# Index scores of a sparse-attention layer: two of four heads summed by VectorE in place of TensorE

## The chip, the cores and the metric

The kernel runs on the eight cores of one Trainium2 chip. The eight cores run one program, two cores for each of the four sequences of the batch; every second tile of 128 queries is a core's own. The metric is the time of the slowest core on the device, in microseconds (us). Engines are named as in the profile: PE is TensorE, ACT is ScalarE, DVE is VectorE, POOL is GpSimd, SP is the queue that issues most transfers.

## The reference, cut to what matters

One decoder layer: a normalised input is projected, group A does native sparse attention (compressed blocks, selected blocks, a sliding window), group B does sparse attention with an indexer, and both are gated and projected back. The change lies in the indexer. For each query it scores every key with four small heads, and keeps 256 keys:

```python
logits = jnp.einsum('bthd,bsd->bths', qi_b, ki) * (IDX_DIM ** -0.5)
score = jnp.einsum('bths,bth->bts', jax.nn.relu(logits), wi_b).astype(jnp.float32)
score = jnp.where(key_pos[None, None, :] <= t[None, :, None], score, NEG)
_, idx = lax.top_k(score, topk)
```

The weights `wi` may have either sign. The kernel multiplies the query of a head by the magnitude of its weight ahead of the relu, so that behind the relu only a sign of plus or minus one is left for each query and head.

## The kernel before, in words

A first part projects keys and values for all 4096 positions. The main part, from about 300 us on, goes over 16 blocks of 128 queries. Block i has `2*i + 2` tiles of keys and runs as steps in a fixed list, `STEPS`: the attention over indexed keys ("dsa"), that over selected blocks ("sel"), and the next block's compressed and window steps ("cmp", "win"). A step is: TensorE makes scores of 128 keys against 512 query columns for two key heads into one of two PSUM buffers `PP`; ScalarE takes the exp into `ET`; TensorE multiplies by the values ("pv"). TensorE makes the scores two turns ahead, and it can start a turn's scores only when the ScalarE instruction two turns back has emptied the buffer.

The index scores of the next block j = i + 1 are mixed into the steps of block i, as turns of their own in the list `TURNS`. A chunk is 512 keys (the last one of an even block 256). For a chunk there are two turns, one for each pair of heads: TensorE makes the products of two heads into `PP`, and ScalarE writes the relu of both into one of four buffers `RR`, used in turn, so that a pair's buffer is used again two chunks later. Chunk 0 comes at the last window step, chunks 1 and 2 behind the first dsa step, then two chunks for each step. The ScalarE instructions of two chunks and a step are thus: four relus, one exp.

From block 6 on (`SUMS_FROM`) TensorE sums the four heads: in `sum_heads` it multiplies each relu by a diagonal matrix of that head's signs, four matmuls that accumulate in a bank of `FF` (two banks in turn, shared with projections and transposes), plus one for the mask at either end. Blocks 1 to 5 let VectorE do four scaled additions for each chunk.

VectorE's order is written out by hand: for block i, add the output projection of block i - 2 to the residual (`residual`, two halves, each waits for TensorE), factors, selection of blocks (`select`), local factors, and then `index_scores(i + 1)`, which copies each chunk's sum from `FF` to `SC`. Behind it come `bracket`, eleven passes of a bisection over `SC` (`search_pass`, line 1420), and the mask `negd` that block i + 1's dsa steps need (`mask_keys`). GpSimd normalises and rotates queries and mixes outputs; before it mixes it waits in `sums_done` for the last chunk of `SC`. The signs that the diagonal matrices hold lie in `wmag[:, 1, :]`, written by GpSimd for each block.

ScalarE's relu of pair m waits for whoever reads the buffer of pair m - 4. Where that is a summed chunk, the wait is for the TensorE sum:

```python
if m >= 4 and PAIRS[m - 4][0] >= SUMS_FROM:
    e.wait_ge(p_sum, SUM[PAIRS[m - 4][0:2]] + 1)
```

All matmuls of `mm` appear in the profile as line 694, all ScalarE operations as line 1002, most VectorE ones under helper lines (1219 addition, 1223 and 1224 scalar operations, 1227 scaled addition), the copy of a sum as line 1365.

Of the kernel before, what the change touches and what calls it, by code (L numbers as in the profile page):

```python
# [10 lines left out]
ALU = mybir.AluOpType  # L11
# [22 lines left out]
def nkeys(i):  # L34
    return (2 * i + 2) * 128


def nchunks(i):
    return (nkeys(i) + 511) // 512
# [42 lines left out]

LATE_READS_FROM = 5
SUMS_FROM = 6

# [43 lines left out]
for i_ in range(NQ):  # L131
# [5 lines left out]
    if nxt_:  # L137
        for ch_ in range(nchunks(i_ + 1)):
            at_ = d0 + 1 + ch_ if ch_ < 2 or i_ >= SELECT_LATE_FROM else d0 + 4 + ch_
            if i_ + 1 >= SUMS_FROM:  # L140
                at_ = d0 - 1 if ch_ == 0 else d0 + 1 + (ch_ - 1) // 2
# [38 lines left out]
TURN = {}  # L180
# [9 lines left out]
SUM = {}  # L190
for t_, turn_ in enumerate(TURNS):
    if turn_[0] == "idx" and turn_[1] >= SUMS_FROM and turn_[3] == 1:
        SUM_AT.setdefault(max(t_ + 1, TURN[FIRST["dsa", turn_[1] - 1]]), []).append(turn_[1:3])
# [56 lines left out]
PAIR = {}  # L250
# [3 lines left out]
PAIRS = list(PAIR)  # L254


def build():
# [29 lines left out]
    with ExitStack() as es:  # L287
        def sbuf(stack, name, shape, dt=F32):
            return stack.enter_context(nc.sbuf_tensor("s_" + name, list(shape), dt))

        def psum(name, shape, dt=F32):
            return es.enter_context(nc.psum_tensor("p_" + name, list(shape), dt))

        def sem(name):
            return es.enter_context(nc.semaphore(name))
# [15 lines left out]
        FF = psum("ff", [128, 2, 512])  # L311
# [75 lines left out]
        with ExitStack() as es2:  # L387
            SC = sbuf(es2, "SC", [128, S_LEN])
            junk8 = sbuf(es2, "junk8", [128, S_LEN], U8)
            RR = [sbuf(es2, "RR%d" % k, [128, 2, 512], BF16)[:] for k in range(2)]  # L390
# [9 lines left out]
            signs = sbuf(es2, "signs", [128, 4, 128], BF16)  # L400
            wmag = sbuf(es2, "wmag", [128, 2, 4])
# [45 lines left out]
        p_sc = sem("p_sc")  # L447
        p_sum = sem("p_sum")
        v_F = sem("v_F")
        p_pv = sem("p_pv")  # L450

        a_sq = sem("a_sq")
# [12 lines left out]
        a_exp = sem("a_exp")  # L465
# [29 lines left out]
        g_qi = sem("g_qi")  # L495
# [65 lines left out]

        def sums_done(e, j):
            if j >= SUMS_FROM:
                e.wait_ge(v_F, SUM[j, nchunks(j) - 1] + 1)
            else:
                e.wait_ge(v_S, 2 * j)

# [124 lines left out]
        def _(e):  # L692
            def mm(out, lhsT, rhs, start, stop):
                return e.matmul(out, lhsT=lhsT, rhs=rhs, start=start, stop=stop, skip_group_check=True)  # L694
# [108 lines left out]
            def bank_free(key):  # L803

                for before in BEFORE[key]:
                    if before[0] == "sum":
                        e.wait_ge(v_F, SUM[before[1:]] + 1)
                    elif before[0] == "out":
                        e.wait_ge(v_out, 2 * before[1] + before[2] + 1)
                    else:  # L810
                        e.wait_ge(a_F, READ[before])
# [39 lines left out]
            def sum_heads(j, ch):  # L851

                n = nkeys(j)
                w = min(512, n - ch * 512)
                first, last = ch == 0, ch * 512 + w == n
                bank_free(("sum", j, ch))
                for pair in range(2):
                    e.wait_ge(a_exp, TURN[j, ch, pair] + 1)
                    m_ = PAIR[j, ch, pair]
                    for h in range(2):  # L860
                        m = mm(FF[:, ch % 2, 0:w], signs[:, 2 * pair + h, :], RR[m_ % 4][:, h, 0:w],
                               pair == 0 and h == 0, pair == 1 and h == 1 and not first and not last)
                if first:
                    m = mm(FF[:, ch % 2, 0:128], ident, mab[:, 0:128], False, not last)
                if last:
                    m = mm(FF[:, ch % 2, w - 128:w], ident, mab[:, 128:256], False, True)
                m.then_inc(p_sum, 1)
# [132 lines left out]
        def _(e):  # L1000
            def act(out, in_, func, **kw):
                return e.activation(out=out, in_=in_, func=func, **kw)  # L1002
# [95 lines left out]
            def x_front(j):  # L1098
                e.wait_ge(d_x2, 16 * (j + 1))
                if j >= 1:  # L1100
                    e.wait_ge(p_F, JOB["xT", j - 1, 0] + 1)
                if j > TANH_FROM:
                    e.wait_ge(v_z, j - TANH_FROM)
                act(xn_b, xt[:], AF.Square, accum_out=st_b[:, 0:1]).then_inc(a_x2, 1)

            def read_out_job(key):
# [15 lines left out]
                elif kind == "qi":  # L1122
                    if j >= 2:
                        e.wait_ge(g_qi, j - 1)
                    if j >= 3:
                        if j - 2 < SUMS_FROM:
                            e.wait_ge(v_R, 2 * (PAIR[j - 2, nchunks(j - 2) - 1, 1] + 1))
# [21 lines left out]
            def read_out_pieces(pieces):  # L1149
                for kind, j, w, part in pieces:  # L1150
                    if kind == "z":
                        if (w, part) == (1, LAST):
                            read_out_job((kind, j, 0))
                    elif kind != "out" and part == LAST:
                        read_out_job((kind, j, w))

            def evict(kind, i):

                e.wait_ge(p_pv, END[kind, i])
                if i >= 1:  # L1160
                    if kind in ("cmp", "win"):
                        e.wait_ge(g_A, i)
                    elif i >= 2 or kind == "sel":
                        e.wait_ge(g_mix, i - (kind == "dsa"))
                act(OA[kind][i % len(OA[kind])][:], OO[:, :, 0:4 * WIDTH[kind]], AF.Copy).then_inc(a_ev, 1)
# [21 lines left out]
            for t, turn in enumerate(TURNS):  # L1187
                e.wait_ge(p_sc, t + 1)
                if turn[0] == "idx":
                    m, j = PAIR[turn[1:]], turn[1]  # L1190
                    n = min(512, nkeys(j) - turn[2] * 512)
                    if m % 4 >= 2:
                        e.wait_ge(v_negd, j)
                    if m >= 4 and PAIRS[m - 4][0] >= SUMS_FROM:
                        e.wait_ge(p_sum, SUM[PAIRS[m - 4][0:2]] + 1)
                    elif m >= 4:
                        e.wait_ge(v_R, 2 * (m - 3))
                    act(RR[m % 4][:, :, 0:n], PP[t % 2][:, :, 0:n], AF.Relu).then_inc(a_exp, 1)
                    continue
                s = turn[1]  # L1200
                kind, i, kt = STEPS[s]
                if s >= 3:
                    e.wait_ge(p_pv, s - 2)
                act(ET[s % 3][:], PP[t % 2][:], AF.Exp, scale=0.125).then_inc(a_exp, 1)
                if s == FIRST[kind, i] and s >= 1:
                    evict(*STEPS[s - 1][0:2])
                read_out_pieces(READS.get(s, ()))
                if s in X_FRONT:
                    x_front(X_FRONT[s])
# [5 lines left out]
        def _(e):  # L1215
            done = Count()

            def tt(out, in0, in1, op):
                return e.tensor_tensor(out=out, in0=in0, in1=in1, op=op)  # L1219
# [6 lines left out]
            def stt(out, in0, scalar, in1, op0, op1):  # L1226
                return e.scalar_tensor_tensor(out=out, in0=in0, scalar=scalar, in1=in1, op0=op0, op1=op1)
# [129 lines left out]
            def index_scores(j):  # L1357

                n = nkeys(j)
                for ch in range(nchunks(j)):  # L1360
                    w = min(512, n - ch * 512)
                    scs = SC[:, ch * 512:ch * 512 + w]
                    if j >= SUMS_FROM:
                        e.wait_ge(p_sum, SUM[j, ch] + 1)
                        e.tensor_copy(out=scs, in_=FF[:, ch % 2, 0:w]).then_inc(v_F, 1)  # L1365
                        continue
                    for h in range(4):
                        m = PAIR[j, ch, h // 2]
                        rr = RR[m % 4][:, h % 2, 0:w]
                        e.wait_ge(a_exp, TURN[j, ch, h // 2] + 1)  # L1370
                        if h == 0:
                            ts(scs, rr, wi[j % 2][:, 0:1], None, ALU.mult).then_inc(v_R, 1)
                        else:
                            e.wait_ge(v_R, 2 * m + h % 2)
                            stt(scs, rr, wi[j % 2][:, h:h + 1], scs, ALU.mult, ALU.add).then_inc(v_R, 1)
                if j >= SUMS_FROM:
                    return
                e.wait_ge(v_R, 2 * (PAIR[j, nchunks(j) - 1, 1] + 1))
                tt(SC[:, 0:128], SC[:, 0:128], mab[:, 0:128], ALU.add).then_inc(v_S, 1)
                tt(SC[:, n - 128:n], SC[:, n - 128:n], mab[:, 128:256], ALU.add).then_inc(v_S, 1)  # L1380

            def bracket(j):
# [3 lines left out]


                sums_done(e, j)
                blocks = nkeys(j) // 256
                if blocks == 2:  # L1390
# [428 lines left out]
```

## Time and profile before

| | |
|---|---|
| Median of 3 runs (lowest to highest) | 1475.63 us (1474.11 to 1485.95) |
| Profiled execution | 1473.77 us |
| its span, slowest core (2) | 1472.2 us |
| spans of the other cores | 1465.6 to 1470.3 us |
| PE busy | 1180.6 us, 80% |
| ACT busy | 1119.7 us, 76% |
| DVE busy | 1012.7 us, 69% |
| POOL busy | 747.1 us, 51% |

The span goes from the first to the last instruction of a core; the execution's own time has 1.6 us around it. Busy shares are means over stages that differ: in the first 300 us transfers and GpSimd matter, later TensorE and ScalarE alternate. A busy TensorE is not one at its peak.

### The profile page before, as it was taken

What the parts mean: (1) busy time and instruction counts of PE and PEld (TensorE: products, weight loads), DVE (VectorE), ACT (ScalarE), POOL (GpSimd) and SP (SyncE); (2) the same over time, 40 slices, a digit from 0 to 9 for tenths busy, and PEclk for the clock granted to TensorE, in tenths of its full rate; (3) what the DMA queues carried; (4) which work ended last, traced back from release to release, by engine and by line L of the source; (5) the groups of instructions that cost most, each with busy time, mean ns of one, the idle gap of its engine ahead of it and who ended that gap; (6) DMA issues with size and microseconds to landing.
All of it is one profiled execution on the core that took longest, in us unless ns stands there. A gap on an engine that the chain in (4) does not pass through costs nothing.

```text
span 1472.2 us, 35699 instructions; the slowest of 8 cores (1465.6 to 1472.2 us)
## 1 busy us (share of the span) xinstructions
PE 1180.6 (80%) x10984; PEld 611.8 (42%) x10984; DVE 1012.7 (69%) x1695; ACT 1119.7 (76%) x1434; POOL 747.1 (51%) x904
## 2 busy tenths in 40 slices
PE   2776666776678777888989898988989889898895
PEld 1444444532333333434444444443434434445453
DVE  1667666347768888878777778795968859769500
ACT  2777774465567767788888889888898988889794
POOL 2468765677777757757455455453606236020201
PEclk9999998877888999999999999999999999999898
DMA  7566653420011011010010100001010010000001
GB/s 223 163 178 168 184 164 109 112 63 20 20 49 48 2 49 34 2 49 18 33 35 15 45 6 32 19 18 33 2 48 2 17 33 2 33 2 2 30 2 44
DMA packets 37619, 77.56 MB, mean 53 GB/s; under 512 B 6848, under 2 KB 16064, under 8 KB 37056
## 3 DMA queue, kind: packets, MB, share of 16 engines
q1 hardware_dynamic: 37440, 75.27, 17.3%
q8 instruction: 100, 1.64, 0.5%
q14 instruction: 79, 0.65, 0.2%
HBM read 66.87 MB, written 8.39 MB: 51 GB/s over the span
## 4 chain that ended last, share of the span: by engine, by line
PE 44%; ACT 16%; DVE 13%; issue 12%; POOL 8%; DMA 5%; ACTq 0%; SPq 0%; DVEq 0%; POOLq 0%
PE p_pp L694 23%; PE p_ff L694 12%; PE p_oo L694 7%; ACT s_ET L1002 7%; DVE s_junk L1420 5%; DMA s_wst<-wQ 3%; ACT s_RR L1002 2%; POOL s_ktmpb L1586 2%; ACT s_xhb L1002 2%; POOL s_ktmp2a L1565 2%; DMA s_xta<-x_all 2%; POOL s_wQb L1558 1%; DVE s_kbufa L1219 1%; PE p_ff L697 1%; DVE s_krota L1219 1%
## 5 line engine op out<-in xcount | busy, mean ns | idle before, releaser
L1002 ACT ACTIVATE s_ET<-p_pp 128x1024 bf16<-128x1024 f32 x644 | 645.3, 1028 | 113.8 <-PE p_pp L694 99.8
L1420 DVE TENSOR_SCALAR_CACHE_REDUCE s_junk<-s_SC,s_thr 128x512 uint8<-128x512 f32 (+14 forms) x165 | 429.6, 2604 | 18.0 <-DVE s_thr L1224 0.6
L694 PEld LDWEIGHTS p_oo<-s_Vaug,s_ET 128*128 128x128 bf16 x4960 | 231.0, 99 | 171.6 <-issue 58.7
L694 PE MATMUL p_oo<-s_Vaug,s_ET 128*128 128x65 bf16 x4960 | 259.2, 196 | 14.5 <-ACT s_OcmpA L1002 9.5
L1586 POOL TENSOR_TENSOR s_OselA<-s_OselA,s_cfB 128x512 f32<-128x512 f32 x16 | 16.7, 1042 | 359.4 <-DVE s_SC L1365 204.3
L694 PE MATMUL p_ff<-s_wQb,s_xhb 128*128 128x512 bf16 (+1 forms) x640 | 163.8, 371 | 30.5 <-ACT s_xhb L1002 19.4
L694 PE MATMUL p_pp<-s_QMT,s_KT 128*128 128x512 bf16 x544 | 165.3, 386 | 26.3 <-ACT s_ET L1002 18.1
L694 PE MATMUL p_pp<-s_i,s_negd 128*128 128x512 bf16 x544 | 171.4, 398 | 0.0
L694 PE MATMUL p_pp<-s_QdT,s_KT 64*128 64x512 bf16 x544 | 110.0, 399 | 12.7 <-ACT s_RR L1002 4.0
L1219 DVE TENSOR_TENSOR s_xr<-p_ff,s_xr 128x512 f32<-128x512 f32 x32 | 21.9, 688 | 129.8 <-PE p_ff L694 129.8
L1224 DVE TENSOR_SCALAR s_thr<-s_thr,s_widths 128x1 f32<-128x1 f32 x330 | 80.5, 244 | 36.3 <-DVE s_thr L1224 0.5
L1365 DVE COPY s_SC<-p_ff 128x512 f32<-128x512 f32 (+1 forms) x60 | 39.3, 668 | 75.6 <-PE p_ff L694 75.5
L1586 POOL TENSOR_TENSOR s_ktmpb<-s_ktmpb 128x256 f32<-128x256 f32 (+2 forms) x192 | 70.4, 367 | 27.6 <-POOL s_ktmpb L1586 0.2
L694 PE MATMUL p_pp<-s_KT,s_QiT 64*128 64x512 bf16 (+1 forms) x284 | 55.4, 381 | 34.5 <-ACT s_ET L1002 16.9
L694 PE MATMUL p_pp<-s_wKb,s_hTa 128*128 128x448 bf16 (+1 forms) x384 | 81.0, 365 | 0.0
L694 PE MATMUL p_ff<-s_wOb,s_mixT 128*128 128x512 bf16 x256 | 79.3, 411 | 1.4 <-ACT s_mixT L1002 1.4
L1564 POOL TENSOR_TENSOR s_ktmp2a<-s_kbufa,s_csa 128x256 f32<-128x256 f32 x32 | 37.8, 1181 | 74.4 <-DVE s_kbufa L1219 74.4
L694 PEld LDWEIGHTS p_ff<-s_wQb,s_xhb 128*128 128x128 bf16 x640 | 51.4, 101 | 57.6 <-issue 38.0
L694 PEld LDWEIGHTS p_pp<-s_QMT,s_KT 128*128 128x128 bf16 x544 | 42.1, 97 | 76.1 <-issue 55.0
L1002 ACT ACTIVATE s_junk<-p_pp 128x1024 bf16<-128x1024 f32 (+1 forms) x70 | 67.0, 1002 | 2.3 <-PE p_pp L694 1.5
L697 PE MATMUL p_ff<-s_i,s_krota 128*128 128x128 bf16 x160 | 14.8, 226 | 66.1 <-DVE s_KT L1277 66.1
L1002 ACT ACTIVATE s_RR<-p_pp 128x1024 bf16<-128x1024 f32 (+1 forms) x72 | 66.9, 981 | 1.1 <-PE p_pp L694 0.9
(196 smaller groups left out, 2151.8 us busy)
## 6 DMA issues: line engine op xcount, KB each, us to landing
s_xta<-x_all SPq DMA_DIRECT2D x32, 512.0 KB, 4.4
s_wst<-wQ SPq DMA_DIRECT2D x32, 291.5 KB, 4.0
s_wst<-w SPq DMA_DIRECT2D x32, 256.0 KB, 3.6
s_xt<-x_own SPq DMA_DIRECT2D x16, 512.0 KB, 3.7
s_xr<-x_own SPq DMA_DIRECT2D x16, 512.0 KB, 3.7
y<-s_xr SPq DMA_DIRECT2D x16, 512.0 KB, 2.7
s_wst<-wO SPq DMA_DIRECT2D x16, 256.0 KB, 3.0
s_csa<-cs_all SPq DMA_DIRECT2D x32, 64.0 KB, 1.8
```

The lines of the kernel that those rows point to most:

```text
L694: return e.matmul(out, lhsT=lhsT, rhs=rhs, start=start, stop=stop, skip_group_check=True)
L697: return e.transpose(out=out, in_=in_, identity=ident)
L1002: return e.activation(out=out, in_=in_, func=func, **kw)
L1219: return e.tensor_tensor(out=out, in0=in0, in1=in1, op=op)
L1224: return e.tensor_scalar(out=out, in0=in0, scalar1=s1, scalar2=s2, op0=op0, op1=op1)
L1365: e.tensor_copy(out=scs, in_=FF[:, ch % 2, 0:w]).then_inc(v_F, 1)
L1420: e.tensor_scalar(out=junk8[:, 0:n], in0=SC[:, 0:n], scalar1=thr[:, 0:1], scalar2=None, op0=ALU.is_ge, op1=ALU.add, accum_out=thr[:, 1:2]) ...
L1558: e.tensor_scalar(out=dst, in0=wst[n % 3][:, 0:w], scalar1=ngain[:, row:row + 1], scalar2=None, op0=ALU.mult).then_inc(g_cast, 1)
L1564: e.tensor_tensor(out=ktmp2[:, 0:n, 0:32], in0=kb[:, 0:n, 32:64], in1=sA, op=ALU.mult)
L1565: return e.tensor_tensor(out=ktmp2[:, 0:n, 32:64], in0=kb[:, 0:n, 0:32], in1=sB, op=ALU.mult)
L1586: return e.tensor_tensor(out=out, in0=in0, in1=in1, op=op)
```

## The change

From block 6 on, TensorE multiplies and adds only heads 0 and 1 of a chunk (with the mask at the ends), and waits for the relu of that pair alone. VectorE, in place of the copy, adds head 2 times its sign to the sum while it takes it out of PSUM (semaphore `v_F`, which frees the bank), and then head 3 times its sign in SBUF (`v_H`, the score is complete). What waited for the finished score waits for `v_H`. A relu of the second pair, whose buffer VectorE now reads, waits for `v_H` of two chunks earlier; one of the first pair waits for `p_sum` as before. The products, the relus and the diagonal matrices are as they were.

```diff
+ON_VECTOR = 2
...
         def sums_done(e, j):
             if j >= SUMS_FROM:
-                e.wait_ge(v_F, SUM[j, nchunks(j) - 1] + 1)
+                e.wait_ge(v_H, SUM[j, nchunks(j) - 1] + 1)
...
-                for pair in range(2):
+                for pair in range((5 - ON_VECTOR) // 2):
                     e.wait_ge(a_exp, TURN[j, ch, pair] + 1)
                     m_ = PAIR[j, ch, pair]
                     for h in range(2):
-                        m = mm(FF[:, ch % 2, 0:w], signs[:, 2 * pair + h, :], RR[m_ % 4][:, h, 0:w],
-                               pair == 0 and h == 0, pair == 1 and h == 1 and not first and not last)
+                        if 2 * pair + h < 4 - ON_VECTOR:
+                            m = mm(FF[:, ch % 2, 0:w], signs[:, 2 * pair + h, :], RR[m_ % 4][:, h, 0:w],
+                                   pair == 0 and h == 0, 2 * pair + h == 3 - ON_VECTOR and not first and not last)
...
                     if m >= 4 and PAIRS[m - 4][0] >= SUMS_FROM:
-                        e.wait_ge(p_sum, SUM[PAIRS[m - 4][0:2]] + 1)
+                        e.wait_ge(v_H if PAIRS[m - 4][2] else p_sum, SUM[PAIRS[m - 4][0:2]] + 1)
...
                     if j >= SUMS_FROM:
+                        e.wait_ge(g_qi, j)
                         e.wait_ge(p_sum, SUM[j, ch] + 1)
-                        e.tensor_copy(out=scs, in_=FF[:, ch % 2, 0:w]).then_inc(v_F, 1)
+                        rr = RR[PAIR[j, ch, 1] % 4]
+                        e.wait_ge(a_exp, TURN[j, ch, 1] + 1)
+                        stt(scs, rr[:, 0, 0:w], wmag[:, 1, 2:3], FF[:, ch % 2, 0:w], ALU.mult, ALU.add).then_inc(v_F, 1)
+                        e.wait_ge(v_F, SUM[j, ch] + 1)
+                        stt(scs, rr[:, 1, 0:w], wmag[:, 1, 3:4], scs, ALU.mult, ALU.add).then_inc(v_H, 1)
                         continue
```

## Rows read from the trace of the kernel before

**Rows 1.** The page, part 4: share of the chain that ended last, by engine.
```profile
PE 44%; ACT 16%; DVE 13%; issue 12%; POOL 8%; DMA 5%; ACTq 0%; SPq 0%; DVEq 0%; POOLq 0%
```

**Rows 2.** Merged chain, 1286 to 1294 us: start us, us, what.
```profile
1285.75 0.87 PE p_pp L694 x4
...
1289.62 0.14 issue
...
1290.15 0.97 PE p_ff L694 x4
1291.12 0.87 PE p_pp L694 x4
```

**Rows 3.** ACT's timeline, block 15: start, us, operation, in brackets idle before it.
```profile
1286.76 1.02 ACT L1002 ACTIVATE s_ET<-p_pp 128x1024 bf16<-128x1024 f32 x1 [0.69 <-PE p_pp L694]
...
1292.13 1.02 ACT L1002 ACTIVATE s_ET<-p_pp 128x1024 bf16<-128x1024 f32 x1 [0.69 <-PE p_pp L694]
```

**Rows 4.** DVE's timeline, from the mask of block 14 to the last sum.
```profile
1270.15 2.22 DVE L1224 TENSOR_SCALAR s_negd<-s_SC,s_thr 128x3840 bf16<-128x3840 f32 x1 [0.18 <-DVE s_thr L1219]
...
1278.11 0.69 DVE L1219 TENSOR_TENSOR s_xr<-p_ff,s_xr 128x512 f32<-128x512 f32 x1 [5.14 <-PE p_ff L694]
...
1285.64 1.29 DVE L1365 COPY s_SC<-p_ff 128x512 f32<-128x512 f32 x2
...
1302.46 0.69 DVE L1365 COPY s_SC<-p_ff 128x512 f32<-128x512 f32 x1 [3.02 <-PE p_ff L694]
```

**Rows 5.** ACT's timeline: second relu of chunk 2, blocks 6, 14 and 15 (of ten).
```profile
585.47 1.06 ACT L1002 ACTIVATE s_junk<-p_pp 128x1024 bf16<-128x1024 f32 x1
...
1187.31 1.07 ACT L1002 ACTIVATE s_junk<-p_pp 128x1024 bf16<-128x1024 f32 x1
...
1285.02 1.06 ACT L1002 ACTIVATE s_junk<-p_pp 128x1024 bf16<-128x1024 f32 x1
```

**Rows 6.** DVE's timeline: copy of chunk 0, blocks 6 and 14 (of ten).
```profile
587.28 1.29 DVE L1365 COPY s_SC<-p_ff 128x512 f32<-128x512 f32 x2
...
1187.42 0.69 DVE L1365 COPY s_SC<-p_ff 128x512 f32<-128x512 f32 x1
```

**Rows 7.** PE's timeline: first dsa matmuls of block 14, wait for block 15's selection.
```profile
1279.70 0.39 PE L694 MATMUL p_pp<-s_QdT,s_KT 64*128 64x512 bf16 x2
...
1382.14 1.01 PE L697 MATMUL p_ff<-s_i,s_QM 128*128 128x128 bf16 x8 [2.85 <-DVE s_QM L1224]
```

**Rows 8.** DVE's groups by form: count, busy us, mean ns, idle before.
```profile
L1219 DVE TENSOR_TENSOR s_xr<-p_ff,s_xr 128x512 f32<-128x512 f32 x32 | 21.9, 688 | 129.8 <-PE p_ff L694 129.8
...
L1227 DVE SCALAR_TENSOR_TENSOR s_SC<-s_junk,s_wi,s_SC 128x512 f32<-128x512 bf16 x12 | 9.0, 751 | 1.3
```

**Rows 9.** DVE's timeline: three dependent scaled additions, block 1 and block 5.
```profile
325.69 4.36 DVE L1227 SCALAR_TENSOR_TENSOR s_SC<-s_RR,s_wi,s_SC 128x512 f32<-128x512 bf16 x3
...
529.52 2.46 DVE L1227 SCALAR_TENSOR_TENSOR s_SC<-s_RR,s_wi,s_SC 128x512 f32<-128x512 bf16 x3
```

**Rows 10.** Busy time in the ten score stretches, POOL alone: the sum.
```profile
sum 119.00, POOL 1.03; mean POOL 0.10
```

**Rows 11.** Stretches and PE's timeline on cores 2 and 1; PEclk: granted clock.
```profile
1286.00:1303.00 17.00, 15.35 (x93) 5.40 (x92) 4.93 (x8) 14.24 (x16) 0.00 (x0) 1.00 0.01 3
1383.00:1388.00 5.00, 5.00 (x30) 2.05 (x29) 0.00 (x0) 3.07 (x3) 2.74 (x3) 0.50 0.01 3
752.00:756.00 4.00, 3.96 (x27) 1.93 (x28) 3.94 (x4) 2.71 (x4) 3.48 (x3) 0.66 0.36 93
...
751.70 0.27 PE L697 MATMUL p_ff<-s_i,s_qirot 128*128 128x128 bf16 x2 [1.80 <-ACT s_xt L1002]
...
823.67 0.27 PE L697 MATMUL p_ff<-s_i,s_qirot 128*128 128x128 bf16 x2 [1.91 <-ACT s_xt L1002]
...
751.51 0.27 PE L697 MATMUL p_ff<-s_i,s_qirot 128*128 128x128 bf16 x2 [1.80 <-ACT s_xt L1002]
...
821.92 0.27 PE L697 MATMUL p_ff<-s_i,s_qirot 128*128 128x128 bf16 x2 [1.91 <-ACT s_xt L1002]
```

More of the change, by code:

```diff
@@ L449, in build @@
         v_F = sem("v_F")
+        v_H = sem("v_H")
         p_pv = sem("p_pv")
```

## The prediction

> **What bounds the kernel now.** I read the chain that ended last first: TensorE has 44% of it, ScalarE 16%, VectorE 13% [rows 1]. The reader is to see that VectorE is not the spine, so work taken from TensorE is not free on VectorE only because VectorE is less busy; what decides is who waits for whom in the stretches where the index scores are made. There are ten of these, one for each block j = 6 to 15, with 60 chunks in all. I looked at that of block 15 in the merged chain and on ScalarE's timeline.
>
> There the chain runs through ScalarE's relu, then 0.14 us of issue, then the index products, the four sum matmuls (0.97 us), the four matmuls of the next attention step (0.87 us for four of the same width, so 0.217 us each), then the exp of that step [rows 2]. ScalarE goes without a gap through four relus and one exp, except for 0.69 us before each such exp, where it waits for exactly this TensorE chain [rows 3]. So in these stretches ScalarE sets the pace, and one sum of each two chunks is on the path: that of the odd chunk, because the step's matmuls stand behind it.
>
> Then VectorE. Its mask for block 14 starts at 1270.15 and takes 2.22 us; it then sits idle for 5.14 us until TensorE has finished an output projection, adds it at 1278.11, goes through selection and factors, and comes to chunk 0 of block 15 only at 1285.64 [rows 4]. That is late: the second relu of chunk 2 starts at 1285.02 [rows 5]. In the kernel before nobody minds, since this relu waits for TensorE's sum of chunk 0 alone, long past. In block 14 the two times are 1187.42 and 1187.31, in block 6 587.28 and 585.47 [rows 5, 6]; these are the smallest and the largest lead of the ten.
>
> Outside these stretches VectorE has room. The mask of block 14 is done at 1272.37, and TensorE asks for it at 1279.70 [rows 4, 7]; the masks of blocks 6 to 13 are 4 to 9 us early in the same way. Only in block 15 is there none: there TensorE stands for 2.85 us for VectorE's selection, which comes right behind the mask [rows 7].
>
> **What each part costs.** *The two matmuls taken away.* 0.43 us for each chunk of 512 (two at 0.217), 0.21 for each of the five half chunks. On the path they count where a step's exp waits behind a sum. By the order of turns that is 17 full and 5 half chunks behind the first pair of each block: 17 x 0.43 + 5 x 0.21 = 8.4 us. It fits into the 0.69 us gap, so nothing else becomes late at once. The sums of chunks 0 and 1 give nothing (below), and those of the even chunks lie beside ScalarE's relus.
>
> *The add that takes the sum out of PSUM.* An addition that reads one operand from PSUM takes 688 ns for 512 columns, the copy that goes 0.69 us, the same scaled addition from SBUF 751 ns [rows 4, 8]; ends 0.69 and 1.57 us (the next point), and I take 0.75, its own operation. The Trainium skill ("VectorE: DVE Perf Modes", section on the TRN2 errata) gives a PSUM source 62 cycles more of fixed cost than an SBUF source. By that, and the 0.96 GHz of the page, the first add would take about 0.82 us, an estimate, and the total below about 0.7 us longer; the rows of PSUM and SBUF reads show no such difference.
>
> *The second add.* It depends on the first. Three dependent ones of this kind take 2.46 us in block 5 [rows 9], so the pitch is (2.46 - 0.75) / 2 = 0.855 us. The same three took 4.36 us early on beside GpSimd. A chunk is thus 0.855 + 0.75 = 1.61 us on VectorE, in place of 0.69. The pace of the chunks is 5.37 us for two (1286.76 to 1292.13 [rows 3]), so VectorE keeps up once it has caught up.
>
> *The new wait.* This is the term that decides. The relu of a second pair overwrites a buffer that VectorE itself now reads, so it waits for the second add of two chunks earlier. For chunk 2 that is chunk 0, the first that VectorE touches. From the old copy's start: 1.61 for the two adds, 0.04 for one more wait on VectorE, 0.14 until ScalarE goes on (the issue time of rows 2) = 1.79 us. For block 15 the relu then starts at 1285.64 + 1.79 = 1287.43 and not at 1285.02: 2.4 us late. For block 6 it is 3.6, for block 14 1.9; for blocks 6 to 15 in order 3.6, 2.8, 2.5, 2.4, 2.1, 2.1, 2.4, 2.1, 1.9, 2.4, together 24.3 us. Queued behind this relu on ScalarE are the exp of the running step and all later relus; TensorE's next index products wait for the relu's PSUM bank, so it stands too. What it hides: the 0.69 us gap before the exp of that step (0.48 in one block), 6.7 us in ten. Left over: 24.3 - 6.7 = 17.6 us. Later relus don't wait again: that of chunk 3 needs chunk 1, which VectorE ends some 3.3 us after its start, while the relu comes three ScalarE operations of some 0.94 us ((5.37 - 0.69) / 5) behind the late one, at about 4.6; the others have about 0.6 us to spare by the same count.
>
> *The end.* In block 15 the search starts behind the last chunk: two adds and a wait for one copy, 1.65 - 0.69 = 0.95 us later, all of it on the path there [rows 7].
>
> *Who else waits.* GpSimd's mixing now waits for the second add too, about 1 us later; it has waited for VectorE up to then anyway, and is busy for 1.03 us of the 119 us of the ten stretches [rows 10]. The wait for the query's signs was met before the relus could run. The bank is free after the first add, in time for the sum two chunks later.
>
> *The clock.* In each stall TensorE has nothing for 2.0 to 3.6 us (block 15: from 1286.62 less 0.43, where the step's matmuls end [rows 2], to 1287.43 + 1.06 + 0.14). All ten stretches ran at full clock, 2.4 GHz; one is shown. After the idle 2.85 us in block 15 the granted clock was 0.50, 1.2 GHz [rows 7, 11]. After an idle 1.80 us at 751.70 core 2 had a mean of 0.66 over 752 to 756. From there to the same instruction one block later it took 823.67 - 751.70 = 71.97 us; core 1, after the same 1.80 us of idling, took 821.92 - 751.51 = 70.41 [rows 11]. So one drop costs 1.56 us there. Bounds: none of ten stalls to all ten, 0 to 15.6 us. I take four, 6 us, as most stalls lie between the row that sometimes dropped and the one that did.
>
> Sum: 17.6 - 8.4 + 0.95 + 6 = +16 us on the profiled execution of 1473.77 us (span 1472.2): 1490 us. The median of the three runs, 1475.63, lies 1.9 us above it, and I leave that to the range.
>
> **The rivals.**
> *VectorE is in time (faster).* If it reached chunk 0 by 1.8 us before that relu there would be no stall: 8.4 us of gain, 4.3 more from the first pair of each block, less 0.95, so 1462 us. It would have to start 1.9 to 3.6 us earlier than it does; its start hangs on TensorE's output projection, which the change leaves where it is [rows 4]. This is the point from which the sign turns. 8%.
>
> *Less than I think (no change).* With adds at the copy's pace (two copies take 1.29 us [rows 4], so a chunk 1.3) each stall is 0.3 us shorter, and if no clock drops it is 10 - 3 = +7 us or less, 1470 to 1482. For it speaks that additions from PSUM and the copy take alike; against it that the second add is a dependent one. 15%.
>
> *Every stall drops the clock (slower still).* 10 + 15.6 = +25.7 us, 1499; the same comes out if the change frees only idle time of TensorE and the 8.4 us don't appear. Against it: ScalarE sets the pace there, so a slow TensorE is partly covered. 15%.
>
> *The adds at double time.* At 1.57 us a chunk takes 3.3 us, more than the pace of 2.7: some 50 chunks x 0.6 and ten stalls longer by 1.6, with the above over 1525 us. Beside GpSimd's work rows 9 show such times; against it, GpSimd rests in these stretches [rows 10]. The Trainium skill ("SBUF — State Buffer", section on SBUF's two separate sides) says that VectorE with two SBUF inputs and GpSimd take a shared pair of ports in turn, for a whole instruction. By that rule only the second add could be held, and the idle GpSimd holds nothing here. 5%.
>
> **How the numbers follow.** The forecast itself, stall and some drops, 1482 to 1497, has 57%. Range: the no-change case in part, the forecast and the slow one: 1479 to 1503, which leaves out the faster rival, the doubled adds and some of the tails. A measurement of this kernel tells about 1%, 14.8 us, from no change: the border on the slow side is 1490.4, in the middle of my forecast. So slower by more: half of 57, 15 and 5, about 0.48; within 1%: 0.44; faster: 0.08.
>
> **What would show it.** In the profile after: a wait of ScalarE for VectorE's s_SC, ten times, 1.9 to 3.6 us each, ahead of the second relu of chunk 2; the gap before later exps 0.26 us in place of 0.69; first add 0.75 and pitch 0.855; the search of block 15 about 1 us later behind its last sum; GpSimd no busier there. How often the clock is below 1.00 in the ten stretches tells the last term. I am wrong in the mechanism if ScalarE does not wait there or VectorE reaches chunk 0 sooner, and in size if the clock holds throughout or drops each time.

## Result and the profile after

The changed kernel takes 1501.8 us, the median of four runs (1498.87 to 1503.36), beside 1474.87 us before (the median of four with one run more than the prediction had). The ratio is 1.0174, its 95% interval 1.0139 to 1.021: slower by 1.7%, or 27 us. The forecast was 1490 (1479 to 1503), slower by more than 1% as the likeliest of the three outcomes. Medians here leave out an execution in which one die ran longer at a lower clock: one of 1542.89 us with the wait alone, one of 1492.42 us with an add more.

The profiled execution took 1503.36 us; its slowest core, core 1, has a span of 1501.8 us, and the others have 1493.5 to 1501.7 us. In the page, the engines' busy times and the chain's shares, which answer to [rows 1]:

```profile
PE 1183.1 (79%) x10864; PEld 604.8 (40%) x10864; DVE 1071.0 (71%) x1755; ACT 1121.9 (75%) x1434; POOL 745.2 (50%) x904
...
PE 43%; DVE 17%; ACT 16%; issue 13%; POOL 7%; DMA 3%; DVEq 1%; SPq 0%; ACTq 0%; POOLq 0%
```

VectorE's share of the chain went from 13% to 17%. TensorE's busy time is 1183.1 us although 110 full-width matmuls and ten of half width are gone; it was 1180.6 us. That is the first hint: the work that is left takes longer.

**The wait is there.** ScalarE's groups by form: count, busy us, mean ns, then idle time before them with what ended it. The relus that now wait, those of second pairs, write both tiles, by turns of block.

```profile
L1005 ACT ACTIVATE s_junk<-p_pp 128x1024 bf16<-128x1024 f32 x64 | 64.3, 1031 | 22.1 <-DVE s_SC L1230 19.1 <-PE p_pp L696 2.1
L1005 ACT ACTIVATE s_RR<-p_pp 128x1024 bf16<-128x1024 f32 x64 | 63.4, 1028 | 6.3 <-DVE s_SC L1230 3.9 <-PE p_pp L696 2.1
```

19.1 + 3.9 = 23.0 us of waiting for VectorE's `SC`, where there was none. ScalarE's and VectorE's timelines show one such wait, that of block 15 (start, us, operation, idle before it); they answer to [rows 3 to 5].

```profile
1311.47 1.05 ACT L1005 ACTIVATE s_junk<-p_pp 128x1024 bf16<-128x1024 f32 x1
1314.47 1.02 ACT L1005 ACTIVATE s_junk<-p_pp 128x1024 bf16<-128x1024 f32 x1 [1.96 <-DVE s_SC L1230]
...
1321.88 1.02 ACT L1005 ACTIVATE s_ET<-p_pp 128x1024 bf16<-128x1024 f32 x1 [1.32 <-PE p_pp L696]
...
1326.88 1.02 ACT L1005 ACTIVATE s_ET<-p_pp 128x1024 bf16<-128x1024 f32 x1 [0.31 <-PE p_pp L696]
```

```profile
1312.78 0.75 DVE L1230 SCALAR_TENSOR_TENSOR s_SC<-s_junk,s_wmag,p_ff 128x512 f32<-128x512 bf16 x1
1313.62 0.75 DVE L1230 SCALAR_TENSOR_TENSOR s_SC<-s_junk,s_wmag,s_SC 128x512 f32<-128x512 bf16 x1
1314.29 0.74 DVE L1230 SCALAR_TENSOR_TENSOR s_SC<-s_RR,s_wmag,p_ff 128x512 f32<-128x512 bf16 x1
...
1332.32 0.75 DVE L1230 SCALAR_TENSOR_TENSOR s_SC<-s_RR,s_wmag,s_SC 128x512 f32<-128x512 bf16 x1
1333.17 4.42 DVE L1403 TENSOR_REDUCE s_junk<-s_SC 128x256 f32<-128x4096 f32 x1
```

The reader is to see that the relu of chunk 2 starts right behind the second add of chunk 0, 1.69 us after the first add has begun. The exp at 1321.88, of the second step behind the stall, then waits 1.32 us for TensorE, longer than the 0.69 us of before, though TensorE has less to do; one step later the exp waits 0.31 us. What differs between the two is TensorE's clock. On TensorE's timeline in the same stretch, two sum matmuls take 0.60 us ahead of the stall, then 0.81 and 1.04 us:

```profile
1312.07 0.60 PE L696 MATMUL p_ff<-s_RR,s_signs 128*128 128x512 bf16 x2
1315.64 0.39 PE L696 MATMUL p_pp<-s_KT,s_QiT 64*128 64x512 bf16 x2 [2.05 <-ACT s_junk L1005]
1315.96 0.81 PE L696 MATMUL p_ff<-s_junk,s_signs 128*128 128x512 bf16 x2
1319.18 1.04 PE L696 MATMUL p_ff<-s_RR,s_signs 128*128 128x512 bf16 x2
...
1411.94 1.01 PE L699 MATMUL p_ff<-s_i,s_QM 128*128 128x128 bf16 x8 [2.47 <-DVE s_QM L1227]
```

The last of these rows is the wait for block 15's selection, 2.47 us where [rows 7] have 2.85. Stretches of blocks 6, 7, 8 and 15, beside the 1.00 of [rows 11]. Such a row gives start and end, length, the busy time of TensorE, its weight loads, VectorE, ScalarE and GpSimd (in brackets the instructions), the granted clock as a share of full speed, the DMA share and GB/s:

```profile
590.00:600.00 10.00, 7.05 (x37) 2.35 (x37) 5.38 (x9) 5.07 (x6) 0.00 (x0) 0.66 0.02 5
652.00:663.00 11.00, 8.22 (x42) 2.63 (x42) 5.82 (x8) 6.71 (x7) 0.00 (x0) 0.69 0.02 4
719.00:731.00 12.00, 8.62 (x45) 2.57 (x43) 6.90 (x12) 7.13 (x8) 0.00 (x0) 0.72 0.02 4
...
1312.80:1333.00 20.20, 16.75 (x93) 5.08 (x92) 11.80 (x16) 16.00 (x17) 0.00 (x0) 0.83 0.01 3
```

**A comparison inside one execution.** In block 7 core 1 lost the clock and core 2 kept it. From the first relu of chunk 0 to the third step behind the last relu (that is what I call a block's stretch from here on), core 1 took 662.32 - 643.01 = 19.3 us, core 2 656.27 - 639.16 = 17.1 us. Stretches and ScalarE's rows, each first of core 1, then of core 2:

```profile
651.00:664.00 13.00, 10.22 (x67) 3.76 (x65) 7.60 (x14) 7.71 (x9) 0.53 (x1) 0.74 0.06 19
...
648.00:661.00 13.00, 9.67 (x92) 4.76 (x91) 9.71 (x15) 10.36 (x12) 3.43 (x4) 1.00 0.02 5
```

```profile
643.01 1.04 ACT L1005 ACTIVATE s_junk<-p_pp 128x1024 bf16<-128x1024 f32 x1
...
662.32 1.02 ACT L1005 ACTIVATE s_ET<-p_pp 128x1024 bf16<-128x1024 f32 x1 [0.51 <-PE p_pp L696]
...
639.16 1.04 ACT L1005 ACTIVATE s_junk<-p_pp 128x1024 bf16<-128x1024 f32 x1
...
656.27 1.02 ACT L1005 ACTIVATE s_ET<-p_pp 128x1024 bf16<-128x1024 f32 x1 [0.32 <-PE p_pp L696]
```

Both had the same stall (2.69 us), so here the clock alone cost 2.2 us.

**All stretches.** I took the same two points in all ten blocks on all eight cores of each kernel's profiled execution, with ScalarE's idle time ahead of the second relu of chunk 2, and the time within these stretches in which the granted clock was 0.50. The sums below are worked out from the traces, one execution of each kernel; the kernels of the lower rows are the experiments of the next section.

| Kernel | ten stretches, mean of 8 cores, us | stall ahead of that relu, us | at the low clock, us, by core | median of the runs, us |
|---|---|---|---|---|
| before | 202.3 | none | 0 | 1474.87 |
| after | 226.0 | 22.7 | 40 to 65 | 1501.8 |
| after, stalls filled | 211.2 | 23.0 | 0, one core 2.4 | 1486.98 |
| before, with the wait alone | 212.3 | 12.3 | 3.4 to 6.1 | 1488.52 |
| two heads left out | 193.3 | none | 0, or 5.4 to 5.6 | 1465.17 |
| chunk 0 on TensorE | 193.4 | none | 2.4 to 5.4 | 1467.26 |
| one head on VectorE | 212.4 | 14.5 | 13.7 to 16.6 | 1485.45 |
| longer stall | 235.1 | 29.7 | 65 to 67 | 1510.89 |
| chunk 0 on TensorE, an add more | 192.8 | none | 2.2 to 5.6 | 1468.17 |

After against before: +23.7 us in the stretches, and 28.3 us in the mean span over the cores. Of the 80 stretches (ten on each of eight cores), 73 had low clock in them. In 68 the clock fell behind the stall. In five, of blocks 12 and 13, it fell 0.8 to 1.4 us ahead of the first relu, before the stall had begun, and there the stall is 0.6 to 1.6 us; the other 75 stalls are 1.9 to 3.5 us. On one core, in both blocks, the clock had come back by then and fell a second time behind such a shorter stall (1.57 and 1.51 us).

### The profile page after: what moved, and what is told of

Its sections match the earlier page's. It is cut to its first block, busy times and chain, and to the rows that moved or that the text cites. A ratio compares the mean times of both kernels' runs of the same rounds, so it can differ in the third digit from the quotient of the medians.

```text
span 1501.8 us, 35639 instructions; the slowest of 8 cores (1493.5 to 1501.8 us)
## 1 busy us (share of the span) xinstructions
PE 1183.1 (79%) x10864; PEld 604.8 (40%) x10864; DVE 1071.0 (71%) x1755; ACT 1121.9 (75%) x1434; POOL 745.2 (50%) x904
## 4 chain that ended last, share of the span: by engine, by line
PE 43%; DVE 17%; ACT 16%; issue 13%; POOL 7%; DMA 3%; DVEq 1%; SPq 0%; ACTq 0%; POOLq 0%
PE p_pp L696 23%; PE p_ff L696 12%; PE p_oo L696 7%; ACT s_ET L1005 7%; DVE s_junk L1428 4%; DVE s_kbufa L1222 2%; DMA s_wst<-wQ 2%; ACT s_xhb L1005 2%; POOL s_ktmpb L1594 2%; POOL s_ktmp2a L1573 2%; DMA s_xta<-x_all 1%; ACT s_RR L1005 1%; DVE s_krota L1222 1%; DVE s_SC L1230 1%; PE p_ff L699 1%
## 5 line engine op out<-in xcount | busy, mean ns | idle before, releaser
L1594 POOL TENSOR_TENSOR s_OselA<-s_OselA,s_cfB 128x512 f32<-128x512 f32 x16 | 17.1, 1070 | 391.6 <-DVE s_SC L1230 237.3
L696 PE MATMUL p_pp<-s_i,s_negd 128*128 128x512 bf16 x544 | 174.5, 404 | 0.0
L696 PE MATMUL p_pp<-s_KT,s_QiT 64*128 64x512 bf16 (+1 forms) x284 | 61.9, 426 | 58.5 <-ACT s_junk L1005 23.3
L1005 ACT ACTIVATE s_junk<-p_pp 128x1024 bf16<-128x1024 f32 (+1 forms) x70 | 67.8, 994 | 22.6 <-DVE s_SC L1230 19.1
L696 PE MATMUL p_ff<-s_wOb,s_mixT 128*128 128x512 bf16 x256 | 81.8, 422 | 1.4 <-ACT s_mixT L1005 1.4
L696 PE MATMUL p_pp<-s_wKb,s_hTa 128*128 128x448 bf16 (+1 forms) x384 | 82.2, 369 | 0.0
L696 PEld LDWEIGHTS p_pp<-s_QdT,s_KT 64*128 64x128 bf16 x544 | 28.5, 93 | 89.9 <-issue 81.7
```

## The experiments

S in the expectations is the theory of the prediction, corrected by the first profile: the wait, less what the freed matmuls give, and a clock that drops in most stalls. L, W, D and N are its rivals as each text states them.

### The wait without the adds

In the kernel before, the relu of a second pair waits for VectorE's copy of two chunks earlier; nothing else changes.

```diff
-                        e.wait_ge(p_sum, SUM[PAIRS[m - 4][0:2]] + 1)
+                        e.wait_ge(v_F if PAIRS[m - 4][2] else p_sum, SUM[PAIRS[m - 4][0:2]] + 1)
```

> The kernel before with one thing of the change: the relu of a second pair waits for VectorE (its copy of the sum of two chunks earlier) in place of TensorE's sum. TensorE still sums four heads, VectorE still only copies. Theory S (the stall of ScalarE behind VectorE's late start, and the clock that drops because of it, are the loss): from the rows of before the relu of chunk 2 is late by 0.9 to 2.6 us, 14.7 us in ten blocks, less 6.7 us of gap that it covers: +8 us, and with a lower clock in about half of the blocks, 1.5 to 2.2 us each, about 1491 us (1484 to 1497). Rival L (the two adds themselves, as load on VectorE, are the loss): none are added, so 1475 us within 3. Rival W (the clock drops since TensorE has less to do in these stretches): it has as much as before, so no drop of the clock, about 1483 us.

Measured: 1488.52 us, ratio 1.0114 (1.0047 to 1.018). Its three executions scatter (1487.19, 1488.52 and 1501.72), so the interval is wide, but it is slower. ScalarE's row of block 15 in this kernel:

```profile
1300.33 1.02 ACT L1002 ACTIVATE s_junk<-p_pp 128x1024 bf16<-128x1024 f32 x1 [1.25 <-DVE s_SC L1365]
```

and its stretches of block 6, where the stall is 2.0 to 2.5 us, and of block 15:

```profile
589.00:597.00 8.00, 5.87 (x33) 2.18 (x31) 2.39 (x7) 4.29 (x6) 0.00 (x0) 0.79 0.04 10
1299.00:1317.00 18.00, 15.45 (x93) 5.26 (x90) 5.19 (x11) 14.92 (x17) 0.00 (x0) 1.00 0.02 5
```

A wait for VectorE by itself, with no add and no matmul moved, makes the kernel slower. The stretches agree with the working of the prediction: in the kernel before, the relu comes 0.14 us ahead of the previous one's end, so ten stalls of 12.3 us together are 13.7 us of lateness; 6.7 of them are hidden by the gap before the exp, which leaves 7.0, and the low clock of block 6 on all cores and of block 13 on five adds some 2.6 us at 1.6 each: 9.6 beside the measured 10.0. Behind the stalls of 0.4 to 1.6 us in the other blocks the clock did not fall; behind those of block 6 it fell on every core. In block 13, on those five cores, it had fallen before chunk 0.

### The freed matmuls alone

TensorE sums heads 0 and 1, VectorE copies that sum, and nobody adds heads 2 and 3: the output lacks them.

```diff
-                for pair in range(2):
+                for pair in range(1):
...
-                               pair == 0 and h == 0, pair == 1 and h == 1 and not first and not last)
+                               pair == 0 and h == 0, h == 1 and not first and not last)
```

> The kernel before with TensorE summing heads 0 and 1 alone and nobody adding the other two: heads 2 and 3 are left out of the index scores, their products and relus are still made. No new wait, no adds. Theory S: the freed matmuls are a gain wherever an exp waits behind a sum, 8.4 us in the later pairs of chunks and 4.3 in the first: about 1462 us (1459 to 1466), and the granted clock stays at 1.00 in the ten stretches. Rival W (less work of TensorE lowers the clock): clock below 1.00 in most of the stretches and 1475 us or more. Rival N (the freed matmuls were beside other work): 1475 us at full clock.

Measured: 1465.17 us, ratio 0.9927 (0.9898 to 0.9955). Two windows of core 0, in blocks 13 and 15:

```profile
1090.00:1104.00 14.00, 11.44 (x66) 3.81 (x68) 4.30 (x7) 13.07 (x15) 0.00 (x0) 1.00 0.02 4
1276.00:1292.00 16.00, 12.01 (x76) 4.04 (x76) 7.04 (x21) 15.07 (x17) 0.00 (x0) 1.00 0.13 40
```

The gain of the freed matmuls is real: 202.3 - 192.2 = 10.1 us in the stretches on the cores that kept the clock, 9.7 us end to end (1474.87 - 1465.17). So the theory that TensorE only idles instead falls. On five of the cores, core 0 among them, block 13's stretch had 5.4 to 5.6 us of low clock and took 23.3 us in place of 21.2; the window above begins behind it. That looks like the rival on which less work lets TensorE's clock fall, but the clock fell 1.2 to 1.4 us ahead of the first relu, where nothing has been taken away since the block before. What TensorE did just ahead of it, on one of these five cores, is two waits:

```profile
1077.67 0.40 PE L694 MATMUL p_oo<-s_Vaug,s_ET 128*128 128x65 bf16 x8 [1.10 <-ACT s_OcmpA L1002]
1080.43 0.61 PE L694 MATMUL p_pp<-s_KT,s_QiT 64*128 64x512 bf16 x2 [1.21 <-ACT s_ET L1002]
```

The same two waits, 1.10 and 1.20 us, stand there on the cores that kept the clock and in the kernel before, which kept it on all. So this is no effect of the freed matmuls that these runs show; why it fell here and not there stays open.

### The stalls filled

The changed kernel, with eight matmuls that nobody reads put into TensorE's queue just ahead of the products that wait for the stalled relu. They start when VectorE's first add has freed the bank.

```diff
+                if TURNS[t][0] == "idx" and TURNS[t][1] >= SUMS_FROM and TURNS[t][2:4] == (3, 0):
+                    j = TURNS[t][1]
...
+                    e.wait_ge(v_F, SUM[j, 0] + 1)
+                    for _ in range(8):
+                        mm(FF[:, 0, :], ident, i4[:], True, True)
```

> The changed kernel with eight matmuls of 512 columns whose result nobody reads, put into TensorE's stall ahead of the products of chunk 3: they write the bank that VectorE's first add of chunk 0 has freed, about 0.85 to 2.6 us behind that add's start, so they end as the late relu does. The relu is as late as before. Theory S with the clock as its dearer half: the ten stretches stay at or near full clock, and 12 to 17 us come back: about 1487 us (1483 to 1491). Rival D (the clock is a mere companion and the stall itself costs all 27 us): 1500 us or more, whatever the clock does.

Measured: 1486.98 us, ratio to before 1.0077 (1.0047 to 1.0107). TensorE's and ScalarE's rows of block 15, and the stretches of blocks 6 and 15:

```profile
1298.99 1.89 PE L696 MATMUL p_ff<-s_i 128*128 128x512 bf16 x8
1300.96 0.39 PE L696 MATMUL p_pp<-s_KT,s_QiT 64*128 64x512 bf16 x2
```

```profile
1299.79 1.02 ACT L1011 ACTIVATE s_junk<-p_pp 128x1024 bf16<-128x1024 f32 x1 [1.95 <-DVE s_SC L1236]
```

```profile
588.00:598.00 10.00, 8.25 (x54) 3.28 (x55) 7.38 (x22) 5.89 (x8) 0.00 (x0) 1.00 0.23 64
...
1298.50:1315.00 16.50, 13.78 (x81) 4.68 (x81) 9.99 (x14) 14.28 (x16) 0.00 (x0) 1.00 0.01 3
```

This is the run that separates the two costs. ScalarE's stall is the same, 1.95 us beside 1.96; only TensorE is not idle in it. The clock stays at full, and 1501.8 - 1487.0 = 14.8 us are gone, 226.0 - 211.2 = 14.8 in the stretches alone. What the stall itself costs beyond the gain is 211.2 - 202.3 = 8.9 us.

The Trainium skill ("TensorE: Matmul & The Clock Gate", section "HAM oscillation — how this bites in real kernels") tells of a kernel whose TensorE waits in each loop step and starts each next step at the low clock, so that the way back up is paid every time and not once. The trace agrees: left empty, 75 stalls of 1.9 to 3.5 us were followed by the low clock 68 times; filled, none was (the one low stretch of that kernel, in block 13, had begun ahead of chunk 0).

### Chunk 0 left to TensorE

The changed kernel, but TensorE sums all four heads of each block's first chunk, VectorE copies that sum, and the relu of chunk 2 waits for the TensorE sum as in before. Chunks 1 and up are as in the change.

```diff
+def on_vector(ch):
+    return ON_VECTOR if ch else 0
...
-                        if 2 * pair + h < 4 - ON_VECTOR:
+                        if 2 * pair + h < 4 - on_vector(ch):
...
+                        if not on_vector(ch):
+                            e.tensor_copy(out=scs, in_=FF[:, ch % 2, 0:w]).then_inc(v_F, 1)
+                            continue
```

> The changed kernel with chunk 0 of each block as before the change (TensorE sums its four heads, VectorE copies, the relu of chunk 2 waits for TensorE's sum); chunks 1 to 7, 50 of 60, have VectorE's two adds. Theory S: no relu waits for VectorE, the clock stays at 1.00, and the gain of the freed matmuls shows: 8.4 + 4.3 us less 0.95 behind block 15's last chunk, about 1463 us (1459 to 1468), faster than both. Rival L (the adds' load): five sixths of the loss stay, 1495 us or more. Rival W (less work of TensorE lowers the clock): 1480 us or more, with the clock below 1.00 in the stretches.

Measured: 1467.26 us, the median of eight runs, ratio 0.9952 (0.9934 to 0.9969): faster than before by half a per cent, and than the change by 34 us. ScalarE in block 15 of this kernel:

```profile
1277.15 1.96 ACT L1014 ACTIVATE s_junk<-p_pp 128x1024 bf16<-128x1024 f32 x2
1279.42 1.02 ACT L1014 ACTIVATE s_ET<-p_pp 128x1024 bf16<-128x1024 f32 x1 [0.31 <-PE p_pp L705]
...
1284.41 1.02 ACT L1014 ACTIVATE s_ET<-p_pp 128x1024 bf16<-128x1024 f32 x1 [0.31 <-PE p_pp L705]
```

VectorE there, and the clock of the stretch:

```profile
1278.38 0.69 DVE L1383 COPY s_SC<-p_ff 128x512 f32<-128x512 f32 x1
1278.98 0.74 DVE L1243 SCALAR_TENSOR_TENSOR s_SC<-s_RR,s_wmag,p_ff 128x512 f32<-128x512 bf16 x1
```

```profile
1278.00:1294.00 16.00, 13.23 (x81) 4.29 (x79) 9.77 (x15) 14.76 (x17) 0.00 (x0) 1.00 0.01 4
```

The two relus ahead of the exp run without a break, although VectorE comes to chunk 0 at 1278.38, after the second of them could start. The exps are 1284.41 - 1279.42 = 4.99 us apart where [rows 3] have 5.37: the 0.69 us gap is 0.31. So the later adds hold nobody up; the one wait for chunk 0, with what followed from it, made the loss. Block 13 again had low clock on seven cores, begun 0.9 to 1.5 us ahead of its first relu, and block 12 on two.

### One head on VectorE

Only head 3 goes to VectorE, added while it takes the sum out; the wait is then for this one add.

```diff
-ON_VECTOR = 2
+ON_VECTOR = 1
...
-                        stt(scs, rr[:, 0, 0:w], wmag[:, 1, 2:3], FF[:, ch % 2, 0:w], ALU.mult, ALU.add).then_inc(v_F, 1)
-                        e.wait_ge(v_F, SUM[j, ch] + 1)
-                        stt(scs, rr[:, 1, 0:w], wmag[:, 1, 3:4], scs, ALU.mult, ALU.add).then_inc(v_H, 1)
+                        stt(scs, rr[:, 1, 0:w], wmag[:, 1, 3:4], FF[:, ch % 2, 0:w], ALU.mult, ALU.add).then_inc(v_F, 1)
```

> The changed kernel with one head on VectorE: TensorE sums three, VectorE adds the fourth while it takes the sum out of PSUM, and that single add is what the relu two chunks later waits for. Theory S: each stall is 0.86 us shorter (one dependent pitch), 24.3 - 8.6 - 6.7 = +9.0 us; one freed matmul for each chunk, -4.2; the clock drops only where the stall is longest, as in the kernel with the wait alone (two blocks), +3: about 1482 us (1478 to 1486). Rival L (the adds as load): half of the change's loss, about 1488 us, and no link with the length of the stalls.

Measured: 1485.45 us, ratio 1.0075 (1.0057 to 1.0093). ScalarE's groups:

```profile
L1004 ACT ACTIVATE s_junk<-p_pp 128x1024 bf16<-128x1024 f32 x64 | 64.4, 1033 | 14.4 <-DVE s_SC L1229 10.4 <-PE p_pp L695 3.7
L1004 ACT ACTIVATE s_RR<-p_pp 128x1024 bf16<-128x1024 f32 x64 | 62.9, 1028 | 3.6 <-DVE s_SC L1229 2.6 <-PE p_pp L695 0.9
```

10.4 + 2.6 = 13.0 us of waiting for VectorE instead of 23.0 (with block 15, where the wait for TensorE ended last, 14.3 on this core), and the clock is lost in blocks 6, 7 and 8, where the stall is 1.8 to 2.6 us, on every core; behind the stalls of 0.4 to 1.5 us in the other blocks it is not (in block 12 or 13 it had fallen ahead of chunk 0 on seven cores). The time lies 3.5 us above what I had expected, within the range given: the clock was lost in three blocks and not in two. The time alone would not rule out rival L (about 1488 us); that the clock falls where the stall is long, and the last experiment below, speak against it.

### A longer stall

The changed kernel, with one more add of the same kind, into a scratch tile, between the first and the second.

```diff
+            XJ = sbuf(es2, "XJ", [128, 512], BF16)
...
+                        stt(XJ[:, 0:w], rr[:, 1, 0:w], wmag[:, 1, 3:4], scs, ALU.mult, ALU.add)
                         stt(scs, rr[:, 1, 0:w], wmag[:, 1, 3:4], scs, ALU.mult, ALU.add).then_inc(v_H, 1)
```

> The changed kernel with one more add for each chunk between the two, into a scratch tile that nobody reads; so the late relu waits 0.67 to 0.86 us longer in each block. Theory S: ten times that, 7 to 9 us more; the clock is down in nearly all blocks already, so little more from it: about 1510 us (1506 to 1515). Rival D (only the drop of the clock matters, and it has happened): 1502 us within 2.

Measured: 1510.89 us, ratio 1.025 (1.0234 to 1.0266). ScalarE's groups:

```profile
L1006 ACT ACTIVATE s_junk<-p_pp 128x1024 bf16<-128x1024 f32 x64 | 64.4, 1030 | 27.6 <-DVE s_SC L1231 24.2 <-PE p_pp L697 2.4
L1006 ACT ACTIVATE s_RR<-p_pp 128x1024 bf16<-128x1024 f32 x64 | 63.1, 1026 | 8.5 <-DVE s_SC L1231 5.5 <-PE p_pp L697 2.7 <-issue 0.3
```

24.2 + 5.5 = 29.7 us of stall, 6.7 more than after, for 9 us more of time. A stall that is longer costs its length, and the low clock's part (65 to 67 us in the stretches beside 40 to 65) grows with it: the clock fell in or behind every one of the 80 stalls, of 2.2 to 4.2 us. The theory on which the stall's length didn't matter any more falls.

### An add more, where nobody waits

The kernel with chunk 0 left to TensorE, with a third operation of the same kind behind the second add of each later chunk, into scratch: VectorE's load without the wait. The change for chunk 0, shown above, is left out here.

```diff
+            XJ = sbuf(es2, "XJ", [128, 512], BF16)
...
                         stt(scs, rr[:, 1, 0:w], wmag[:, 1, 3:4], scs, ALU.mult, ALU.add).then_inc(v_H, 1)
+                        e.wait_ge(v_H, ADDED[j, ch] + 1)
+                        stt(XJ[:, 0:w], scs, 1.0, scs, ALU.mult, ALU.add)
```

> The kernel with chunk 0 on TensorE, with a third add for each of the 50 other chunks behind the second one, into a scratch tile; no relu waits for it. It takes what VectorE does for a chunk from 1.6 to 2.5 us, about the pace of the chunks (2.4 to 2.7 us). Theory S: load on VectorE costs nothing where nobody waits, save behind the last chunk of block 15: at most 2 us above the kernel with chunk 0 on TensorE, 1468 us (1466 to 1471). Rival L (the adds as load): some 12 us more, 1480 us.

Measured: 1468.17 us, ratio 0.9967 (0.9954 to 0.998). VectorE's rows in block 15:

```profile
1281.84 0.75 DVE L1244 SCALAR_TENSOR_TENSOR s_SC<-s_RR,s_wmag,s_SC 128x512 f32<-128x512 bf16 x1
1282.71 0.69 DVE L1244 SCALAR_TENSOR_TENSOR s_XJ<-s_SC 128x512 bf16<-128x512 f32 x1
1283.32 0.74 DVE L1244 SCALAR_TENSOR_TENSOR s_SC<-s_junk,s_wmag,p_ff 128x512 f32<-128x512 bf16 x1
```

Fifty adds more on VectorE (0.69 us for a full chunk) cost 1 us by the medians (1468.17 beside 1467.26) and 2.4 us in the mean span over the cores, none of it in the stretches (192.8 beside 193.4). Rival L had 12 us. VectorE's load is not what slowed the change down.

Another buffer for the second pairs, which would take the wait away without touching the sums, was not tried.

## Why the prediction was right, and where it missed

The direction and the new wait came as forecast, and 1501.8 us lies in the range, though only 1.2 us below its end; the sum, 1490, was 12 us short, and the profiled execution for which it was made, 1503.36, lies just beyond the range. What came is the rival in which every stall drops the clock, given 15%, and not the forecast proper (1482 to 1497, given 57%).

*The bound, right.* ScalarE sets the pace in the stretches, and TensorE's sum is on the path only in the gap before the exp.

*The freed matmuls, nearly right in size.* Forecast 8.4 us, and 4.3 more where no stall swallows the first pair's share: 12.7 in that case. The kernel with two heads left out, which has no stall, gave 10.1 us in the stretches. The gap before the exp went from 0.69 to 0.31 us, not 0.26, and in some blocks the last, half chunk gave nothing.

*The adds, right.* VectorE's groups by form in the kernel after (min, median and longest duration in ns):

```profile
L1230 DVE SCALAR_TENSOR_TENSOR s_SC<-s_junk,s_wmag,p_ff x30: 479/748/749, 590.1 to 1327.8; 128x512 f32<-128x512 bf16 x28, 128x256 f32<-128x256 bf16 x2
L1230 DVE SCALAR_TENSOR_TENSOR s_SC<-s_junk,s_wmag,s_SC x30: 484/751/753, 590.9 to 1328.7; 128x512 f32<-128x512 bf16 x28, 128x256 f32<-128x256 bf16 x2
```

748 ns for the first against the 0.75 taken, 751 for the second, 0.84 us from one to the other (1313.62 - 1312.78) against 0.855. The higher price of a PSUM source that the Trainium skill gives ("VectorE: DVE Perf Modes", section on the TRN2 errata), 0.82 us by my estimate, does not show here: the add with one operand in PSUM is 3 ns shorter than that with both in SBUF. The measurement decides. Double times, the last rival, occurred nowhere in this group: the longest took 749 ns, in the group of the second adds 753, and on all eight cores 754.

*The new wait, right.* It came where it was placed, ahead of the second relu of chunk 2. In block 15 it ends 1.69 us after VectorE's first add begins (forecast 1.79). Lateness was forecast at 24.3 us in ten blocks; 22.7 us of idle, plus the 1.4 us by which these relus used to overlap the ones before, is 24.1. The stall less the gain was to cost 17.6 - 8.4 = 9.2 us; the filled kernel shows 8.9.

*The tail, half missed.* The adds behind the last chunk cost what was forecast: in the mean over the cores the search of block 15 starts 3.44 us behind the end of the last relu, 2.46 with two heads left out, so 0.98 us for the 0.95. But the freed matmuls bring this last sum sooner, by 0.43 us (2.89 before, 2.46 with two heads left out), and that was not counted. TensorE still waits for VectorE's selection there, 2.47 us where [rows 7] have 2.85, so what is left of the lateness is on the path: from the last relu to TensorE's first matmul behind the selection it is 82.2 us where it was 81.8.

*The clock, wrong in size.* This is the step that failed: "I take four, 6 us". The price of one drop came out: forecast 1.56 us, measured 14.8 us over 73/8 = 9.1 stretches a core, which is 1.6. In part that is luck, since 1.56 was taken from one pair of cores in another stage, and beside the filled kernel one drop costs 0.6 to 2.5 us, by block and by how long the clock stays low. A slow TensorE is indeed partly covered there: 14.8 us for 54.8 us at the low clock, in the mean over the cores. The number of drops was wrong: nine of ten stretches had it, nearly all behind the stall. I had weighed one idle of 1.80 us that did so on one core and not on another against one of 2.85 us that did, and put the stalls halfway between; the bound "all ten", 15.6 us, was the nearer one. With 14.8 in place of 6 the sum is 1473.8 + 8.9 + 14.8 = 1497.5 us. The rival that said so, each stall drops the clock, gave 1499. Of the 5.9 us from 1497.5 to the profiled 1503.36, 3.1 lie in the stretches of the slowest core, which had more low clock than the mean (they took 229.3 us, 26.8 more than on the slowest core before); the other 2.8 lie outside the stretches.

*What stays open.* In the mean over the cores the span grew by 28.3 us, the stretches by 23.7. Of the other 4.6 us, 0.9 lies before block 6, where the kernels are the same, 2.9 between the stretches and 0.8 behind the last one, the tail among it. Between the stretches the clock was low for 4.3 us in the kernel before and for 10.5 us after, and in the other kernels, too, more low clock there mostly goes with more time: 6.1 us and 1.4 more with the stalls filled, 10.0 and 2.4 with chunk 0 on TensorE, 13.3 and 3.8 with the wait alone, 16.3 and 5.3 with the longer stall, but 12.6 and 5.6 with an add more. Why it fell there no run tells.

## What to carry to other kernels

Before work moves from one engine to another, ask where the new engine stands in its own order when the first piece arrives, and who reuses the buffer that it will then be reading: here 50 of 60 chunks moved without harm, and the first chunk of each block cost more than all of them gave. Leave the first piece with the old engine, and the same change turns from 1.7% slower to 0.5% faster. A stall of some 2 us or more that TensorE spends empty was mostly paid twice here, in its length and again at the lower clock behind it; on the path, count the second payment for each such stall, and where the stall can't be removed, matmuls in it whose result is not used can give the second payment back (14.8 of 27 us here).

## What the runs showed of the hardware

- The clock fell to 0.50 (1.2 GHz) behind 68 of 75 stalls of 1.9 to 3.5 us in the kernel after, behind 24 of 24 of 1.8 to 2.6 us with one head on VectorE, in or behind 80 of 80 of 2.2 to 4.2 us with the longer stall, behind 8 of 8 of 2.0 to 2.5 us with the wait alone, and behind none of 0.4 to 1.6 us in the kernels with one head or with the wait alone; in the kernel after it fell behind two stalls of 1.5 and 1.6 us on a core on which it had fallen shortly before. For the same stall it fell on some cores and not on others (block 7 after: 2.7 us on all, low on three of eight).
- It also fell ahead of chunk 0 of block 13 on four to seven cores in several kernels, behind waits of 1.10 and 1.20 us that the kernel before has too, without a fall; it cost 2.1 us with two heads left out. Why there was not tested.
- Eight matmuls in the gap, 1.89 us of work, let the clock fall behind none of 80 stalls.
- An add with one operand in PSUM took 748 ns for 512 columns, one with both in SBUF 751.
